# A streamed decoder layer on eight cores: each weight panel loaded by two transfers, rows 0 to 95 and rows 96 to 127

## The chip, the cores and the metric

The kernel runs as one program on the 8 NeuronCores of one Trainium2 chip. The metric is the device time of one execution, in microseconds (us), taken on the slowest core. The matrix engine (TensorE) is PE in the profile, its weight loads PEld, VectorE is DVE, ScalarE is ACT, GpSimd is POOL and SyncE is SP. SP's queue issues every transfer of this kernel.

## The reference, cut to what matters

One layer of a decoder trunk: a residual stream x of 256 positions by 2048 columns in float32, 16 learned positions ahead of it, and two token mixers in parallel behind one projection.

```
h   = RMSNorm(x)
z   = h @ W_in                                  # q, k, v, gates, low-rank factors
y_a = GLA(...) @ W_a                            # gated linear attention, chunked
y_b = MLA(...) @ W_b                            # latent attention, 16 heads
x   = x + (sigmoid(g_a) * y_a + sigmoid(g_b) * y_b) @ W_out
g, u = split(RMSNorm(x) @ W_gate_up);  x = x + (silu(g) * u) @ W_down     # hidden size 5632
```

All weights are float32 and are read once. Few rows stand against them, so the work per byte of weight is small.

## The kernel before

A core owns 64 of the 256 positions (a chunk of the sequence) and one half of the columns of the output, so two cores share a chunk, and no core talks to another. Each core streams all the weights that it needs from HBM, in one fixed order that is written out ahead of time (`ORDER`, made by `stream_order`): 268 panels. A panel is a block of 128 SBUF partitions by 2048 float32 values, 8 KB in each partition, 1 MB in all, and it lies contiguously in HBM. Three kinds are narrower: "LK" (640 KB), eight of "UK" (512 KB) and the four last ones, "END" (256 KB each).

The panels go through a ring of seven SBUF buffers, `raw[0]` to `raw[6]`; panel p goes into `raw[p % RAW]`. Each buffer has a semaphore of its own, `raw_in[p % RAW]`. A transfer adds 16 to it when all of it has landed, and every user of a panel waits for that in `landed`.

The ring is fed by `stream` on SP. Ahead of the transfer of panel p it waits for two things: the matrix engine has used panel p - 7 (`used`, the buffer is free), and panel p - 4 has landed (`UNDER_WAY = 4`, so at most four panels are on their way). Then it issues the transfer, line L350 of the profile. The wait for landing is recorded at L323, inside `landed`. Between the first panels SP also issues the inputs (x, the keys) and some small constant tables. Of these, the tables of cosines and sines and the attention mask have 64 rows, and so have the two stores of the output at the end (L379, 128 KB each, from `ys`).

The matrix engine takes most panels in `own_panel` (L1137): after `landed`, eight matmuls, each with a 64-column slice of activations as the loaded weights and 512 columns of the panel as the moving side. Panels named "C", "K", "UK" and "LK" go another way: ACT and DVE first split them into a high and a low part (L535, L848), and the matrix engine then makes three products of them (L1116, L1117, L1121). They all lie in the first 300 us. From about 400 us on the stream consists of the output projections and the feed-forward layer ("WO", "GU", "DN"), which all go through `own_panel`.

Of the kernel before, what the change touches and what calls it, by code (L numbers as in the profile page):

```python
# [36 lines left out]
P = 128  # L37
# [103 lines left out]
RAW = 7  # L141

UNDER_WAY = 4


TURNED_X = (2, 3, 5, 6)
# [11 lines left out]
def build(nc, x_keys, x_own, lk, uk, last_panel, panels, w2, gains, consts, out):  # L158
    ctx = ExitStack()
    with ctx:  # L160
        named = {}

        def s(name):
            if name not in named:
                named[name] = ctx.enter_context(nc.semaphore(name))
            return named[name]
# [5 lines left out]
        def put(name, shape, dt=F32, at=None):  # L172
            size = -(-4 * int(np.prod(shape[1:])) // 32) * 32
            if at is None:
                at = top[0]
                top[0] += size
            assert BASE + at + size <= nc.sbuf_usable_end, (name, BASE + at + size - nc.sbuf_usable_end)
            return nc.alloc_sbuf_tensor_at(name, list(shape), dt, offset=BASE + at)

        raw = [put(f"raw{k}", [P, PANEL]) for k in range(RAW)]  # L180
# [131 lines left out]
        raw_in = [s(f"raw_in{k}") for k in range(RAW)]  # L312
# [6 lines left out]
        def width(p):  # L319
            return WIDTH.get(ORDER[p][0], PANEL)  # L320

        def landed(engine, p):
            engine.wait_ge(raw_in[p % RAW], 16 * (p // RAW + 1))  # L323

        def high_of(p):
            name, j = ORDER[p]
# [4 lines left out]
        @block.sync  # L331
        def _(sp):
            taken_panels = [0]

            def stream(a, b):
                for p in range(a, b):
                    if p >= RAW:
                        sp.wait_ge(used, p - RAW + 1)
                        landed(sp, p - UNDER_WAY)
                    name, j = ORDER[p]  # L340
                    if name == "LK":
                        src = lk
                    elif name == "UK":
                        src = uk[j]
                    elif name == "END":
                        src = last_panel[END_PIECES[j]]
                    else:
                        src = panels[taken_panels[0]]
                        taken_panels[0] += 1
                    sp.dma_start(raw[p % RAW][:, 0:width(p)], src).then_inc(raw_in[p % RAW], 16)  # L350

            def const(t, name):
                sp.dma_start(t, consts[name]).then_inc(s(f"{name}_in"), 16)

            sp.dma_start(gain[:, :], gains).then_inc(s("gain_in"), 16)
            sp.dma_start(x2[:, :, :], x_own).then_inc(s("x2_in"), 16)
            stream(0, 1)
            const(ident[:, :], "ident")
            for half in range(2):
                f = slice(half * (D // 2), (half + 1) * (D // 2))  # L360
                for j, (k0, n) in enumerate(KEY_TILES):
                    if j == 2:
                        sp.wait_ge(s("x_zero"), 1)
                    sp.dma_start(xs[0:n, j, f], x_keys[k0:k0 + n, f]).then_inc(s(f"x_in{j}_{half}"), 16)
                stream(half + 1, half + 2)
            stream(3, 4)
            const(unfold[:, :], "unfold")
            sp.dma_start(w2s[ROPE:LK, :], w2).then_inc(s("w2_in"), 16)
            const(dup[:, :, :], "dup")
            for t, name in ((cos2, "cos2"), (sin2, "sin2")):  # L370
                sp.dma_start(t[0:T, :], consts[name][0:T, :]).then_inc(s(f"{name}_in"), 16)
            stream(4, RAW + 1)
            const(after[:, :], "after")
            const(rot2[:, :], "rot2")
            sp.dma_start(mask[0:T, :], consts["mask"][0:T, :]).then_inc(s("mask_in"), 16)
            stream(RAW + 1, PANELS)
            for c in range(2):
                sp.wait_ge(s(f"y_out{c}"), 1)
                sp.dma_start(out[:, c * 512:(c + 1) * 512], ys[:, c, :]).then_inc(s(f"out_done{c}"), 16)  # L379
            for c in range(2):  # L380
                sp.wait_ge(s(f"out_done{c}"), 16)
# [136 lines left out]
        def _(act):  # L518
# [10 lines left out]
            def split_to(p_last):  # L529
                while at_panel[0] < len(SPLIT) and SPLIT[at_panel[0]] <= p_last:  # L530
                    i, p = at_panel[0], SPLIT[at_panel[0]]
                    landed(act, p)
                    if i:
                        act.wait_ge(used, SPLIT[i - 2 if ORDER[p][0] == "UK" and ORDER[p][1] >= 2 else i - 1] + 1)
                    A(high_of(p), raw[p % RAW][:, 0:width(p)], ACT.Copy).then_inc(hi_done, 1)  # L535
                    at_panel[0] += 1
# [566 lines left out]
        def _(pe):  # L1103
# [21 lines left out]
            def own_panel(name, j, stationary, nk=2):  # L1125

                p, n = AT[name, j], BLOCK_OF[name, j]
                _, first, end = BLOCKS[n]
                cols = PANEL // nk
                if j == first and n >= 2:  # L1130
                    pe.wait_ge(s("evac"), n - 1)
                landed(pe, p)
                w = raw[p % RAW][:, :].rearrange("p (k c) -> p k c", k=nk)
                for k in range(0, nk, 2):
                    for c in range(cols // 512):
                        for d in range(2):
                            last = M(psum[d * T:(d + 1) * T, 2 * (n % 2) + c, :], stationary(nk * (j - first) + k + d, c),  # L1137
                                     w[:, k + d, c * 512:(c + 1) * 512], start=j == first and k == 0,
                                     stop=j == end - 1 and k == nk - 2 and name != "DN")
                last.then_inc(used, 1)  # L1140
# [510 lines left out]
```

## Time and profile before

| what | value |
|---|---|
| median of 3 runs | 874.27 us (854.35 to 877.35) |
| profiled execution, its own time | 852.82 us |
| span of the profiled execution, slowest core | 851.0 us (all cores 846.0 to 851.0 us) |
| PE busy | 679.7 us, 80% |
| ACT, DVE, POOL busy | 173.0, 148.1, 104.1 us |
| read from HBM by the core | 276.59 MB, 325 GB/s over the span |
| time that the packets of the transfer queue took, share of 16 engines | 97.8% |

The span runs from the first to the last instruction of the core that was slowest. Some 2 us of the execution's own time lie outside it. "DMA share" in the rows below is the mean busy share of the core's 16 DMA engines in a stretch; a packet is counted where it starts, so a short stretch can show a little over 1. PEclk is the granted clock of the matrix engine, 1.00 for full speed.

### The profile page before, as it was taken

What the parts mean: (1) busy time and instruction counts of PE and PEld (TensorE: products, weight loads), DVE (VectorE), ACT (ScalarE), POOL (GpSimd) and SP (SyncE); (2) the same over time, 40 slices, a digit from 0 to 9 for tenths busy, and PEclk for the clock granted to TensorE, in tenths of its full rate; (3) what the DMA queues carried; (4) which work ended last, traced back from release to release, by engine and by line L of the source; (5) the groups of instructions that cost most, each with busy time, mean ns of one, the idle gap of its engine ahead of it and who ended that gap; (6) DMA issues with size and microseconds to landing.
All of it is one profiled execution on the core that took longest, in us unless ns stands there. A gap on an engine that the chain in (4) does not pass through costs nothing.

```text
span 851.0 us, 8830 instructions; the slowest of 8 cores (846.0 to 851.0 us)
## 1 busy us (share of the span) xinstructions
PE 679.7 (80%) x3696; PEld 320.5 (38%) x3696; DVE 148.1 (17%) x198; ACT 173.0 (20%) x278; POOL 104.1 (12%) x116
## 2 busy tenths in 40 slices
PE   3999999999999999998656668666666766666665
PEld 1677657665646664345111114111111211211221
DVE  0545442312112323101011110000000000000000
ACT  1645242444224543331000010000000000000000
POOL 2045200026003457300000000000000000000000
PEclk9999999999999999999999999999999999999999
DMA  8999899999999999999999999999999999999996
GB/s 228 313 330 291 273 329 323 326 337 335 340 329 338 334 338 327 340 335 336 334 318 337 336 336 337 333 340 337 339 333 336 336 340 336 341 329 339 340 333 225
DMA packets 40519, 277.42 MB, mean 326 GB/s; under 512 B 4784, under 2 KB 5360, under 8 KB 7840
## 3 DMA queue, kind: packets, MB, share of 16 engines
q1 hardware_dynamic: 40480, 276.87, 97.8%
q8 instruction: 29, 0.48, 0.2%
q14 instruction: 10, 0.08, 0.0%
HBM read 276.59 MB, written 0.26 MB: 325 GB/s over the span
## 4 chain that ended last, share of the span: by engine, by line
DMA 56%; PE 42%; issue 0%; SPq 0%; POOL 0%; DVE 0%; ACT 0%; DVEq 0%; POOLq 0%; ACTq 0%
DMA raw<-in_panels 54%; PE psum L1137 19%; PE psum L1116 4%; PE psum L1121 4%; PE psum L1117 4%; DMA xs<-in_keys 2%; PE psum L1165 1%; PE psum L1150 1%; PE psum L1304 1%; PE psum L1252 1%; PE psum L1388 1%; PE psum L1184 1%; PE psum L1385 0%; PE psum L1305 0%; PE psum L1306 0%
## 5 line engine op out<-in xcount | busy, mean ns | idle before, releaser
L1137 PE MATMUL psum<-raw,xg 128*64 128x512 f32 x704 | 174.9, 620 | 90.2 <-DMA raw<-in_panels 90.2
L1137 PEld LDWEIGHTS psum<-raw,xg 128*64 128x64 f32 x704 | 46.9, 139 | 208.9 <-DMA raw<-in_panels 133.4
L1137 PE MATMUL psum<-raw,h_own 128*64 128x512 f32 x480 | 114.5, 619 | 10.5 <-DMA raw<-in_panels 10.5
L1137 PEld LDWEIGHTS psum<-raw,h_own 128*64 128x64 f32 x480 | 32.6, 140 | 68.1 <-issue 66.0
L1137 PE MATMUL psum<-raw,a 128*64 128x512 f32 x168 | 40.7, 604 | 21.7 <-DMA raw<-in_panels 21.7
L1116 PE MATMUL psum<-h_hi,whi 128*128 128x272 f32 (+1 forms) x208 | 53.7, 294 | 0.0
L1117 PE MATMUL psum<-h_lo,whi 128*128 128x272 f32 (+1 forms) x208 | 52.5, 287 | 0.0
L865 DVE SCALAR_TENSOR_TENSOR zs<-psum,r2d,zs 64x1024 f32<-64x1024 f32 x11 | 14.0, 1276 | 205.4 <-ACT zs L548 205.4
L848 DVE TENSOR_TENSOR wlo<-raw,whi 128x2048 fp32r<-128x2048 f32 (+2 forms) x21 | 39.3, 1870 | 59.9 <-ACT whi L535 59.7
L548 ACT ACTIVATE zs<-psum,r2d 64x1024 f32<-64x1024 f32 x11 | 12.2, 1110 | 183.9 <-PE psum L1137 183.9
L1137 PE MATMUL psum<-raw,om 128*64 128x512 f32 x128 | 31.0, 604 | 18.7 <-DMA raw<-in_panels 18.6
L1137 PE MATMUL psum<-raw,sa 128*64 128x512 f32 x128 | 31.0, 604 | 18.1 <-DMA raw<-in_panels 18.1
L863 DVE TENSOR_TENSOR zs<-psum,zs 64x1024 f32<-64x1024 f32 x13 | 15.8, 1216 | 141.1 <-ACT zs L548 141.1
L1116 PEld LDWEIGHTS psum<-h_hi,whi 128*128 128x128 f32 (+1 forms) x208 | 38.4, 185 | 4.9 <-issue 4.0
L1117 PEld LDWEIGHTS psum<-h_lo,whi 128*128 128x128 f32 (+1 forms) x208 | 38.5, 185 | 0.0
L535 ACT ACTIVATE whi<-raw 128x2048 fp32r<-128x2048 f32 (+2 forms) x21 | 32.6, 1551 | 22.7 <-PE psum L1121 19.5
L548 ACT ACTIVATE zs<-psum 64x1024 f32<-64x1024 f32 x13 | 13.3, 1020 | 104.6 <-PE psum L1137 100.0
L1137 PE MATMUL psum<-raw,og 128*64 128x512 f32 x128 | 29.9, 601 | 0.0
L1137 PEld LDWEIGHTS psum<-raw,a 128*64 128x64 f32 x168 | 10.4, 136 | 50.5 <-DMA raw<-in_panels 34.9
L1137 PE MATMUL psum<-raw,u 128*64 128x512 f32 x128 | 29.0, 595 | 0.0
L1121 PE MATMUL psum<-h_hi,wlo 128*128 128x272 f32 (+1 forms) x208 | 28.2, 287 | 0.0
L1121 PEld LDWEIGHTS psum<-h_hi,wlo 128*128 128x128 f32 (+1 forms) x208 | 26.8, 185 | 0.0
(232 smaller groups left out, 691.0 us busy)
## 6 DMA issues: line engine op xcount, KB each, us to landing
raw<-in_panels SPq DMA_DIRECT2D x255, 1024.0 KB, 12.3
raw<-in_uk SPq DMA_DIRECT2D x8, 512.0 KB, 9.5
xs<-in_keys SPq DMA_DIRECT2D x4, 512.0 KB, 15.4
raw<-in_end SPq DMA_DIRECT2D x4, 256.0 KB, 5.4
raw<-in_lk SPq DMA_DIRECT2D x1, 640.0 KB, 22.8
x<-in_own SPq DMA_DIRECT2D x1, 512.0 KB, 5.8
out<-ys SPq DMA_DIRECT2D x2, 128.0 KB, 2.3
xs<-in_keys SPq DMA_DIRECT2D x2, 64.0 KB, 16.0
```

What stands on the lines that cost most here:

```text
L535: A(high_of(p), raw[p % RAW][:, 0:width(p)], ACT.Copy).then_inc(hi_done, 1)
L548: A(o, psum[T:2 * T, 2 * (n % 2):2 * (n % 2) + banks, :], ACT.Copy, **({} if scale is None else {"scale": scale[T:2 * T, :]})).then_inc(s( ...
L848: V.tensor_tensor(wlo[p % RAW][:, 0:n], raw[p % RAW][:, 0:n], high_of(p).bitcast(F32), ALU.subtract).then_inc(lo_done, 1)
L863: V.tensor_tensor(o, even, o, ALU.add).then_inc(s("evac"), 1)
L865: V.scalar_tensor_tensor(o, even, scale[0:T, :], o, ALU.mult, ALU.add).then_inc(s("evac"), 1)
L1116: M(o, w, rhs_hi[:, k0 + k, :], start=start and k == 0, stop=False)
L1117: M(o, w, rhs_lo[:, k0 + k, :], start=False, stop=False)
L1121: last = M(psum[0:step, KEYS + c, 0:S], lo[:, k, c * step:(c + 1) * step], rhs_hi[:, k0 + k, :], start=False, stop=stop and k == nk - 1)
L1137: last = M(psum[d * T:(d + 1) * T, 2 * (n % 2) + c, :], stationary(nk * (j - first) + k + d, c), w[:, k + d, c * 512:(c + 1) * 512], start ...
L1150: last = TR(psum[:, TURN, t * T:(t + 1) * T], zs[:, t * P:(t + 1) * P], ident[0:T, 0:T])
L1165: last = TR(psum[:, TURNED_X[f % 4], k0:k0 + n], xs[0:n, j, f * P:(f + 1) * P], ident[0:n, 0:n])
L1184: last = M(psum[:, b, 0:S], w2s[ROPE:LK, t * P:(t + 1) * P], lr[ROPE:LK, :], start=True, stop=True)
```

## The change

Every panel is loaded by two transfers, both issued by SP one right behind the other. The first carries partitions 0 to 95 (768 KB of a 1 MB panel), the second partitions 96 to 127 (256 KB). Both add 16 to the same semaphore of the panel's buffer, so `landed` waits for 32 per use of the buffer. The order of the panels, the ring of seven, the rule of four panels on their way, and all that the other engines do are as they were. The length of the contiguous run in each row, 8 KB, stays too.

```diff
+UPPER = 96
...
         def landed(engine, p):
-            engine.wait_ge(raw_in[p % RAW], 16 * (p // RAW + 1))
+            engine.wait_ge(raw_in[p % RAW], 32 * (p // RAW + 1))
...
-                    sp.dma_start(raw[p % RAW][:, 0:width(p)], src).then_inc(raw_in[p % RAW], 16)
+                    for rows in (slice(0, UPPER), slice(UPPER, P)):
+                        sp.dma_start(raw[p % RAW][rows, 0:width(p)], src[rows, :]).then_inc(raw_in[p % RAW], 16)
```

## Rows read from the trace of the kernel before

**Rows 1.** The page: busy time, slices of the span, queues

```profile
PE 679.7 (80%) x3696; PEld 320.5 (38%) x3696; DVE 148.1 (17%) x198; ACT 173.0 (20%) x278; POOL 104.1 (12%) x116
...
DMA packets 40519, 277.42 MB, mean 326 GB/s; under 512 B 4784, under 2 KB 5360, under 8 KB 7840
...
q1 hardware_dynamic: 40480, 276.87, 97.8%
```

**Rows 2.** The page: chain that ended last, by engine and by line

```profile
DMA 56%; PE 42%; issue 0%; SPq 0%; POOL 0%; DVE 0%; ACT 0%; DVEq 0%; POOLq 0%; ACTq 0%
DMA raw<-in_panels 54%; PE psum L1137 19%; PE psum L1116 4%; PE psum L1121 4%; PE psum L1117 4%; DMA xs<-in_keys 2%; PE psum L1165 1%; PE psum L1150 1%; PE psum L1304 1%; PE psum L1252 1%; PE psum L1388 1%; PE psum L1184 1%; PE psum L1385 0%; PE psum L1305 0%; PE psum L1306 0%
```

**Rows 3.** Windows by stage: stretch, length, busy us by engine, PEclk, DMA share, GB/s

```profile
0.00:50.00 50.00, 35.40 (x176) 21.47 (x177) 16.31 (x26) 18.60 (x33) 10.02 (x19) 1.00 0.95 280
50.00:200.00 150.00, 149.06 (x952) 99.53 (x951) 57.81 (x71) 58.51 (x78) 30.45 (x30) 1.00 0.96 315
200.00:400.00 200.00, 197.94 (x1182) 108.34 (x1182) 42.35 (x64) 69.09 (x132) 60.57 (x67) 0.99 1.00 336
400.00:835.00 435.00, 288.40 (x1360) 88.75 (x1357) 30.32 (x35) 25.66 (x33) 3.09 (x2) 0.99 1.00 336
835.00:851.00 16.00, 8.89 (x38) 2.38 (x34) 1.28 (x2) 1.19 (x2) 0.00 (x0) 0.95 0.57 186
```

**Rows 4.** Waits of SP's queue over the whole span: us, times, longest

```profile
SPq L323 <- DMA raw<-in_panels: 576.1, 220, 4.0
SPq L350 <- PE psum L1121: 66.0, 17, 6.4
SPq L350 <- PE psum L1137: 55.4, 35, 2.6
```

**Rows 5.** Line L350: duration of its issues, ns min/median/max

```profile
L350 SPq DMA_DIRECT2D raw<-in_panels x255: 327/328/2137, 1.6 to 831.6; - x128
```

**Rows 6.** The page: transfers, KB each, us from issue to landing

```profile
raw<-in_panels SPq DMA_DIRECT2D x255, 1024.0 KB, 12.3
raw<-in_uk SPq DMA_DIRECT2D x8, 512.0 KB, 9.5
...
out<-ys SPq DMA_DIRECT2D x2, 128.0 KB, 2.3
...
gain<-in_gains SPq DMA_DIRECT2D x1, 28.0 KB, 1.9
```

**Rows 7.** Timeline from 700 us: two panels in the feed-forward stage

```profile
700.50 1.94 PE L1137 MATMUL psum<-raw,xg 128*64 128x512 f32 x8 [1.38 <-DMA raw<-in_panels]
700.51 3.09 SPq L350 DMA_DIRECT2D raw<-in_panels  x2
...
703.24 1.94 PE L1137 MATMUL psum<-raw,xg 128*64 128x512 f32 x8 [0.81 <-DMA raw<-in_panels]
```

**Rows 8.** Windows, short: loads alone; with 64-row loads among them; the output stores

```profile
20.00:21.50 1.50, 1.50 (x6) 0.80 (x6) 0.98 (x3) 0.97 (x2) 0.00 (x0) 1.00 1.06 421
26.00:28.50 2.50, 2.50 (x8) 0.30 (x4) 0.04 (x1) 0.00 (x0) 0.00 (x0) 1.00 1.07 213
849.50:850.00 0.50, 0.00 (x0) 0.00 (x0) 0.00 (x0) 0.00 (x0) 0.00 (x0) 0.50 0.93 213
```

**Rows 9.** Window around the first small load, 28 KB in 128 rows

```profile
1.50:2.50 1.00, 0.00 (x0) 0.00 (x0) 0.00 (x0) 0.51 (x1) 1.00 (x2) 1.00 0.18 33
```

## The prediction

> **What bounds the kernel now.** I read the page's busy line first. The matrix engine is busy for 679.7 of 851.0 us, and the packets of the transfer queue take 97.8% of the 16 DMA engines' time [rows 1]. The chain that ended last names a weight panel's transfer for 54% of the span [rows 2]. The windows by stage then show where which of the two binds [rows 3]. From 200 us to 835 us the DMA share is 1.00 and the rate 336 GB/s. From 50 to 200 us the matrix engine is busy for 149.06 of 150 us, and the DMA share is still 0.96 at 315 GB/s. SP's waits say the same: 576.1 us for a panel to land, and 66.0 + 55.4 us for a buffer that the matrix engine had not yet given back [rows 4]. Two panels of the feed-forward stage show the beat: 1.94 us of matmuls, then idle until the next panel has landed [rows 7].
>
> So the pace is that of the panels. A panel of 1.0486 MB at 336 GB/s takes 3.12 us, and at 315 GB/s 3.33 us. By bytes, 50 to 200 us hold 315 x 150 = 47.3 MB or 45.1 panels, and 200 to 835 us hold 336 x 635 = 213.4 MB or 203.5 panels. Everything that changes the time of a panel on the DMA engines is multiplied by about 200; nothing that happens on PE, DVE, ACT or POOL changes here.
>
> **What the change adds on SP.** 268 more issues, at 0.328 us each in the steady state [rows 5], are 88 us of SP's queue. SP waits for 576.1 us for landings, so it has that time. The second piece of a panel enters the queue 0.33 us later than the first, and behind it stands only the wait for the next panel. Three older panels, 9 us of work at 3.12 us each, are still under way at that moment (a panel lands 12.3 us after its issue, four beats of 3.12 us are 12.5 [rows 6]). That cover hides the issue. If it were gone, the cost would be 268 x 0.33 = 88 us. I cost it at nothing.
>
> **What it adds in packets.** The data rows stay as they are, 8 KB each. The packets under 512 B number 4784 now [rows 1], and each added transfer brings 16 more that report completion, one on each DMA engine. The nearest price is the first small load, 128 rows of 224 B with its 16 completions: 0.18 of 16 engines for 1.00 us is 2.9 us of engine time over 144 packets, 20 ns each [rows 9]. So an engine does 268 x 20 ns = 5 us more. Its bounds are 0 and 5 us; I take 5, since the engines have no free time from 200 us on.
>
> **What it does to the pace of a panel.** This is the term that decides. No transfer of 96 or of 32 rows stands in the trace, so I bound it by the rows nearest to it.
>
> The two output stores cover 64 rows each. In the half microsecond in which they run alone, the DMA engines are busy to 0.93 and yet move only 213 GB/s. Loads of 128 rows moved 421 GB/s at a share of 1.06 in a good stretch [rows 8]. So engines that are just as busy move half as much when the transfer covers only half of the rows. On the load side, the stretch from 26 to 28.5 us, where small tables of 64 rows are mixed with panels, also shows 213 GB/s at a share of 1.07 [rows 8]. Loads into few rows slow what runs beside them, and the DMA engines' busy time doesn't show it. That stretch has other small loads in it, so it supports the price without proving it.
>
> The second piece, 0.262 MB in 32 rows, I price at the 64-row rate: 0.262 / 213 GB/s = 1.23 us. At a full share the stores would have run at 213 / 0.93 = 229 GB/s, or 1.15 us for the piece. I take 1.2. The first piece, 0.786 MB in 96 rows, can't beat today's pace: 0.786 / 336 = 2.34 us. Its first 64 rows alone, at 213 GB/s, need 0.524 / 213 = 2.46 us, with the remaining 32 rows beside them. I take 2.4. If the two pieces follow one another, a panel takes 3.6 us, between 3.49 and 3.69, in place of 3.12. The lowest value is that nothing changes, 3.12 us. The highest is the whole panel at the 64-row rate, 1.0486 / 213 = 4.92 us. I take 3.6: every DMA engine works through its queue in order, and both pieces are spread over the same busy engines.
>
> The Trainium skill speaks against this change. "SBUF — State Buffer", section "Can I just issue two DMAs to hit both halves?", says that two concurrent transfers, one to partitions from 0 and one from 64, gained only 6% over one of them, since both use the same 16 engines. The same page, in "Door 1: The DMA port swizzle", gives 16 ports of 27.2 GB/s each, of which rows 0 to 63 reach eight and rows 64 to 127 the other eight. By that the first piece would take 0.524 / 218 = 2.41 us and the second 1.20 us, together 3.61 us; with 6% of overlap 3.40 us. That is an estimate from the page, and the 213 GB/s of the trace agrees with its 218.
>
> **The sum**, against the profiled execution's own 852.8 us. From 200 to 835 us: 203.5 x (3.60 - 3.12) = +97.5 us. From 50 to 200 us the matrix engine sets part of the pace: 45.1 x 3.60 = 162 us against 150, +12; it is 7 at 3.49, 16 at 3.69, and if the engine's own waits add to it in full 45.1 x 0.48 = 22. Up to 50 us some ten panels pass among other inputs, 0 to +5, I take 3. The last 16 us carry 3 MB: +1. Completions: +5. The sum is +118, which gives 971 us. The median of the three runs shown, 874.27 us, lies 21 us above the profiled execution; the sum says nothing of that spread, and I add nothing for it.
>
> **The rivals.**
>
> (a) Pieces of different panels run side by side. Four panels are under way, so a DMA engine that is early can be in the second piece of one panel while another is in the first piece of the next. A pace of 3.40 gives 203.5 x 0.28 = 57, plus 4, 2, 1 and 5: 922 us; at 3.25 it gives 26 + 0 + 1 + 1 + 5: 886 us. For it speaks that over a whole panel all rows get the same bytes as before. Against it speaks that SP issues a new panel only when one has landed, which keeps the engines in step.
>
> (b) The other side: not slower. The good stretch moved 421 / 1.06 = 397 GB/s per full share, 2.64 us for a panel [rows 8], against the 3.12 us at which panels come now [rows 3]. Those 0.48 us are time in which the DMA engines wait for the memory. If the waits that the two pieces cause fall into that time, the pace stays at 3.12 and only the completions are left: 853 to 858 us. It decides if the engines drift apart by over 1.2 us, the length of the second piece, so that work for all rows is always at hand. A gain has a place only from 50 to 200 us, where the share is 0.96 [rows 3]: 4% of 150 is 6 us, 847 us.
>
> (c) Worse: both pieces run at the narrow rate. At 4.92 us a panel the terms are 203.5 x 1.80 = 366, 45.1 x 4.92 - 150 = 72, 18, 5 and 5: 1319 us. It needs the engines to collide within the 96-row piece as they do in a 64-row transfer. A third of the way there, at 4.0 us, gives 203.5 x 0.88 = 179, plus 30, 9, 2 and 5: 1078 us. Against it speaks that 96 rows reach beyond the first 64.
>
> (d) The change does nothing of this, since the chip joins the two transfers: that looks like (b), 853 us.
>
> **How the numbers follow.** The forecast, pieces one after the other at 3.49 to 3.69 us, spans 940 to 1000 us: chance 0.53. Rival (a), 875 to 940: 0.18. Rivals (b) and (d), 845 to 860: 0.12. Rival (c), over 1000: 0.15, of which 0.04 lie above 1060. A gain of over 2%, for which no row speaks: 0.02. A measurement of this kernel can tell 2% from no change. The range from 880 to 1060 us leaves out 0.12 + 0.02 below and 0.04 above, and next to nothing of (a). Faster 0.02, same 0.12, slower 0.53 + 0.18 + 0.15 = 0.86. The likeliest is 971 us.
>
> **What the profile after would show.** The windows from 200 us on should show 291 GB/s (1.0486 / 3.6) with a DMA share that stays at 1.00, so each packet takes longer. L350 should be issued about 0.33 us at a time, twice for a panel, and SP's waits for a buffer (66.0 + 55.4 us) should shrink, since panels now come later than the matrix engine gives buffers back. The first pair of a panel should land about 14 us after its issue, four beats of 3.6. The matmuls of a panel in the feed-forward stage stay at 1.94 us, with idle time near 1.7 us ahead of them. If the rate stays at 336, (b) holds; near 310, (a); near 213, (c). The forecast is wrong if the engines drift apart within the four panels under way, or if 96 rows are dealt to them in a way that collides. It would also be too low if the matrix engine's longer idle time cost it its clock: at half speed 1.94 us become 3.9, above 3.6. The row of the stores shows 0.50 once the engine has stopped [rows 8]; over the waits between panels the clock is 0.99 [rows 3], so I leave that out.

## The result, and the profile after

The kernel with two transfers per panel took 1188.63 us (1185.67 to 1210.56, 6 runs); the kernel before took 875.04 us (854.35 to 882.11, 6 runs). An execution sometimes falls into a slower state, in which the cores of a die have a lower granted clock and take some per cent longer, whatever the kernel; the ratio of after to before, 1.388 with a 95% interval of 1.382 to 1.393, is taken from the executions outside it and so isn't that of the two medians. The forecast was slower, 971 us with a range of 880 to 1060 us. The direction was right, and the size wrong by more than the range: +118 us were forecast, and the profiled executions stand at 852.8 and 1185.7 us, +333 us.

The page of the kernel after, against [rows 1] and [rows 2]:

```profile
PE 822.0 (69%) x3696; PEld 357.7 (30%) x3696; DVE 151.8 (13%) x198; ACT 173.3 (15%) x278; POOL 110.2 (9%) x116
...
DMA packets 44809, 277.46 MB, mean 234 GB/s; under 512 B 9072, under 2 KB 9648, under 8 KB 12128
...
q1 hardware_dynamic: 44768, 276.88, 100.0%
...
DMA 91%; PE 5%; SPq 2%; issue 1%; ACT 0%; DVEq 0%; DVE 0%
```

The bytes are the same, and 9072 - 4784 = 4288 small packets were added, 268 x 16. That is what one completion on each of the 16 DMA engines would add for every second piece. The engines are as busy as before, 100.0% against 97.8%, and the rate over the span fell from 326 to 234 GB/s. The chain that ended last is now DMA for 91% of the span.

The windows by stage after, columns as in [rows 3]:

```profile
0.00:50.00 50.00, 31.78 (x140) 18.35 (x140) 14.03 (x25) 17.82 (x31) 6.79 (x17) 0.97 0.97 214
50.00:200.00 150.00, 123.52 (x742) 89.52 (x742) 47.07 (x59) 40.29 (x60) 28.60 (x20) 0.92 1.02 238
200.00:400.00 200.00, 170.19 (x932) 98.36 (x930) 41.65 (x48) 59.53 (x95) 45.10 (x44) 0.91 1.02 253
400.00:1165.00 765.00, 485.59 (x1844) 148.41 (x1844) 47.77 (x64) 54.43 (x91) 29.70 (x35) 0.81 1.01 233
```

A panel of 1.0486 MB takes 4.41, 4.14 and 4.50 us in the last three rows, where 3.60 was forecast and [rows 3] gave 3.33 and 3.12. From the share and the rate one also gets the mean time of one 8 KB row on its engine: 16 engines x share x 8.192 KB / rate. That is 0.39 us in [rows 3] and 16 x 1.01 x 8.192 / 233 = 0.57 us here. This quotient is used below for every run. A row took an engine 45% longer, and no engine was idle for it in the record. The trace also holds the time of every single row. From 450 to 760 us before, 70% of the 8 KB rows took 0.31 us, and the others longer. After, under 1% took so little, and the middle half lay between 0.51 and 0.57 us: it isn't that a few rows wait long, nearly all are slow.

Waits of SP's queue, the counterpart of [rows 4], and the issues, for [rows 5] and [rows 6]:

```profile
SPq L326 <- DMA raw<-in_panels: 901.4, 252, 5.0
...
SPq L354 <- PE psum L1125: 1.7, 4, 0.6
SPq L354 <- PE psum L1141: 1.5, 5, 0.4
```

```profile
L354 SPq DMA_DIRECT2D raw<-in_panels x510: 310/420/2334, 1.6 to 1161.6; - x170
```

```profile
raw<-in_panels SPq DMA_DIRECT2D x255, 768.0 KB, 9.3
raw<-in_panels SPq DMA_DIRECT2D x255, 256.0 KB, 17.1
```

SP still waits for 901 us for landings, so its issues, 0.42 us at the median, are hidden. Its waits for a buffer shrank from 121 to 3.2 us: the matrix engine now always gives buffers back in time. Both pieces count on one semaphore, so of the two landing times only the later one says when the panel was complete: 17.1 us, 3.8 beats of 4.50.

The timeline in the feed-forward stage, against [rows 7]:

```profile
799.80 3.59 PE L1141 MATMUL psum<-raw,xg 128*64 128x512 f32 x8 [2.21 <-DMA raw<-in_panels]
...
804.39 1.94 PE L1141 MATMUL psum<-raw,xg 128*64 128x512 f32 x8 [1.00 <-DMA raw<-in_panels]
...
809.12 2.87 PE L1141 MATMUL psum<-raw,xg 128*64 128x512 f32 x8 [2.79 <-DMA raw<-in_panels]
```

Some panels take 3.59 us in place of 1.94: the granted clock is 0.81 in the mean of this stage (0.99 in [rows 3]). Each still ends before the next panel is there: the waits ahead of them are for the DMA.

### The profile page after: what moved, and what is told of

The parts are those of the page before. It is cut to its first block, busy times and chain, and to the rows that moved or that the text cites. A ratio compares the mean times of both kernels' runs of the same rounds, so it can differ in the third digit from the quotient of the medians.

```text
span 1183.9 us, 9098 instructions; the slowest of 8 cores (1115.6 to 1183.9 us)
## 1 busy us (share of the span) xinstructions
PE 822.0 (69%) x3696; PEld 357.7 (30%) x3696; DVE 151.8 (13%) x198; ACT 173.3 (15%) x278; POOL 110.2 (9%) x116
## 2 busy tenths in 40 slices
DMA packets 44809, 277.46 MB, mean 234 GB/s; under 512 B 9072, under 2 KB 9648, under 8 KB 12128
## 4 chain that ended last, share of the span: by engine, by line
DMA 91%; PE 5%; SPq 2%; issue 1%; ACT 0%; DVEq 0%; DVE 0%
DMA raw<-in_panels 88%; PE psum L1141 3%; DMA raw<-in_lk 2%; SPq L354 2%; DMA raw<-in_uk 1%; PE psum L1308 0%; SPq L368 0%; PE psum L1120 0%; PE psum L1310 0%; PE psum L1309 0%; PE psum L1330 0%; PE psum L1121 0%; PE psum L1125 0%; PE psum L1333 0%; PE psum L1541 0%
## 5 line engine op out<-in xcount | busy, mean ns | idle before, releaser
L1141 PE MATMUL psum<-raw,xg 128*64 128x512 f32 x704 | 238.4, 812 | 158.6 <-DMA raw<-in_panels 158.6
L1120 PE MATMUL psum<-h_hi,whi 128*128 128x272 f32 (+1 forms) x208 | 64.3, 334 | 24.3 <-ACT whi L539 24.3
L1141 PE MATMUL psum<-raw,a 128*64 128x512 f32 x168 | 56.1, 803 | 35.2 <-DMA raw<-in_panels 35.2
L1121 PE MATMUL psum<-h_lo,whi 128*128 128x272 f32 (+1 forms) x208 | 62.2, 324 | 0.0
L1141 PE MATMUL psum<-raw,sa 128*64 128x512 f32 x128 | 41.4, 780 | 27.4 <-DMA raw<-in_panels 27.4
L1141 PE MATMUL psum<-raw,om 128*64 128x512 f32 x128 | 38.3, 728 | 25.7 <-DMA raw<-in_panels 25.0
L1120 PEld LDWEIGHTS psum<-h_hi,whi 128*128 128x128 f32 (+1 forms) x208 | 46.6, 224 | 30.2 <-ACT whi L539 17.1
L1121 PEld LDWEIGHTS psum<-h_lo,whi 128*128 128x128 f32 (+1 forms) x208 | 46.4, 223 | 0.0
L1154 PEld LDWEIGHTS psum<-ident,zs 64*128 64x128 f32 x252 | 20.0, 152 | 29.7 <-issue 20.3
L1154 PE MATMUL psum<-ident,zs 64*128 64x64 f32 x252 | 24.4, 243 | 6.3 <-DVE zs L869 6.0
## 6 DMA issues: line engine op xcount, KB each, us to landing
raw<-in_panels SPq DMA_DIRECT2D x255, 256.0 KB, 17.1
```

Of the source, the lines that this page charges most:

```text
L1120: M(o, w, rhs_hi[:, k0 + k, :], start=start and k == 0, stop=False)
L1121: M(o, w, rhs_lo[:, k0 + k, :], start=False, stop=False)
L1154: last = TR(psum[:, TURN, t * T:(t + 1) * T], zs[:, t * P:(t + 1) * P], ident[0:T, 0:T])
```

## The experiments

The experiments were run in three sets, each on one chip and each with the kernel before beside it (862.7 to 900.9 us; its lowest is 862.7, 864.1 and 863.0 us in the three sets: runs 1 to 3 with the 96-row run of 5, then run 4 with 7 and rows 0 to 63 of 5, then the rest). Windows and rates are those of each run's slowest core. The question after the result was where a panel's 4.50 us arise.

**1. Is it the number of transfers?** Two transfers of all 128 rows, each with half of the columns:

```diff
-                    for rows in (slice(0, UPPER), slice(UPPER, P)):
-                        sp.dma_start(raw[p % RAW][rows, 0:width(p)], src[rows, :])...
+                    for part in range(2):
+                        columns = slice(part * width(p) // 2, (part + 1) * width(p) // 2)
+                        sp.dma_start(raw[p % RAW][:, columns], src[:, columns])...
```

> Two transfers per panel as in the changed kernel, but each has all 128 rows and half of the columns (4 KB a row); nothing is left out. Theory 1, a cost of each added transfer: the changed kernel pays 4.45 - 3.12 = 1.3 us per panel for its second transfer, so this one pays it too: pace near 4.4 us a panel, about 1180 us. Theory 2, the rows that a transfer covers (how rows and DMA engines meet at the SBUF): all 128 rows are covered each time, the pace stays at 3.1 to 3.2 us, 855 to 880 us, and packets of 4 KB rise by no more than the small completions.

It took 884.76 to 921.19 us (median 887.23, 3 runs), some 2.5% over the kernel before. From 450 us on its rate is 329 GB/s, a panel in 3.19 us. Theory 1 is out: a second transfer costs less than 0.1 us a panel, rows of half the length included. The time lies some 5 us above the upper end that theory 2 gave.

```profile
450.00:850.00 400.00, 261.10 (x1198) 78.90 (x1194) 29.09 (x34) 23.50 (x30) 3.09 (x2) 0.98 1.00 329
```

**2. The cut at row 64.** `UPPER = 64`.

> The changed kernel with the cut at row 64: two transfers of 64 rows. Theory 1 (cost per transfer): as the changed kernel, about 1188 us. Theory 2a, the pieces run one after the other at the rate of the 64-row stores, 213 to 229 GB/s: 4.6 to 4.9 us a panel, 1230 to 1310 us. Theory 2b, pieces of different panels overlap as the engines drift apart: nearer to 4.4 us, about 1190 us.

Its two runs lie far apart, 1114.28 and 1210.34 us, so no finer verdict than "about as slow as the change" is drawn. The profiled one, the slower, gives 230 GB/s from 450 us on, 4.56 us a panel. Both runs lie below the 1230 us at which theory 2a starts, but 4.56 us is so near to its 4.6 that the fixed order of pieces isn't excluded. Theories 1 and 2b expect the same time, and this run doesn't part them.

**3. Which partitions?** The same two pieces of 64 rows, read from HBM in the same way, but written to every second partition:

```diff
+                    for part, rows in enumerate((slice(0, UPPER), slice(UPPER, P))):
+                        sp.dma_start(raw[p % RAW][part:P:2, 0:width(p)], src[rows, :])...
```

> As the run with two transfers of 64 rows, same reads from HBM in the same order, but the first goes to partitions 0, 2, 4, ... and the second to 1, 3, 5, ... (the panels' rows are laid out to match, so nothing is left out). Theory S, the loss lies on the SBUF side, in which partitions a transfer covers: spread over all 128 partitions, the pace is clearly better than with rows 0 to 63 and 64 to 127, 3.2 to 4.0 us, 870 to 1080 us. Theory H, the loss lies in how the rows are read from HBM or in the number of transfers: the time is that of the 64-row halves within 2%.

863.98 us (863.74 to 864.16, 4 runs), beside 862.70 to 886.78 us of the kernel before. The whole loss is gone, below even theory S's 870 us, with the number, the size, the order and the sources of the transfers those of run 2. The two windows, first the blocks of neighbours, then every second partition:

```profile
450.00:1090.00 640.00, 407.56 (x1546) 126.57 (x1542) 41.76 (x57) 46.18 (x77) 15.79 (x22) 0.80 1.02 230
```

```profile
450.00:835.00 385.00, 254.21 (x1188) 76.38 (x1190) 27.58 (x33) 22.48 (x29) 3.09 (x2) 1.00 1.00 339
```

The reader is to compare the last two numbers: a share of 1.02 moves 230 GB/s, a share of 1.00 moves 339. One row's time on its engine is 0.58 against 0.39 us. The reads from HBM are the same, so the loss lies on the side of SBUF.

**4. The same with four narrow transfers.** Once to partitions 0, 4, 8, ... and so on (`raw[p % RAW][part:P:4, ...]`), once to four blocks of 32 neighbours.

> Four transfers of 32 rows per panel, the first to partitions 0, 4, 8, ..., the next to 1, 5, 9, ... (rows laid out to match, nothing left out). Theory P, only the partitions that a transfer covers matter: each of the four reaches across all 128 partitions, so the time is near the kernel before, within 3%, in spite of four transfers. Theory N, narrow transfers and their completions cost by themselves: three added completions of 20 ns per engine and panel are 16 us, or more if the two-transfer run with columns (887 us) is a sign of a cost per transfer: 24 us for one added, 72 for three, about 930 us.

> Four transfers of 32 neighbouring rows per panel: 0 to 31, 32 to 63, 64 to 95, 96 to 127. Theory P: as bad as the two blocks of 64 (which cover the same half of the partitions for the same share of the time), 1110 to 1210 us. Theory R, what counts is how many rows a transfer has (a narrower one is worse still): over 1300 us. The contrast with the run of four spread transfers has equal counts, sizes and reads.

Spread: 870.46 us (870.42 and 870.49). Blocks: 1129.29 and 1162.79 us. Theory P holds for both. Three added transfers cost some 6 us against the lowest 864.13 us of the kernel before on that chip. Neither the 16 us of three completions at 20 ns each is there nor the 72 us of theory N, three times what run 1 had cost. The blocks aren't worse than halves, so it isn't the width of a transfer.

What blocks cost differs from core to core, though, and the time is that of the slowest. Two cores of the profiled execution with four blocks, core 3 and then core 6:

```profile
450.00:990.00 540.00, 352.31 (x1692) 117.51 (x1690) 40.71 (x49) 45.09 (x69) 13.46 (x20) 0.97 1.02 309
450.00:990.00 540.00, 337.67 (x1344) 109.84 (x1340) 35.79 (x44) 40.56 (x64) 13.86 (x20) 0.83 1.02 235
```

The same program moves 309 GB/s on one core and 235 on another, both at a share of 1.02. In run 2 the cores lie between 229 and 282 GB/s (450 to 1000 us), with the change only between 234 and 254 (450 to 1090 us). What decides it for a core isn't shown.

**5. One block at a time.** From the first WA panel on, only a part of each panel is loaded, the rest of those weights left out. First rows 0 to 95:

> The changed kernel up to panel 102; from the first WA panel on, rows 96 to 127 of each panel are not loaded (that quarter of the weights is whatever lay in the buffer), so the 96-row transfer stands alone. Theory A, as forecast, the 96-row piece costs 2.4 us and the loss sits elsewhere (the 32-row piece or the fixed cost of a transfer): rate near 327 GB/s from there on, the run 440 + 161 x 2.4 + 10 = about 840 us. Theory B, the engines collide within the 96-row piece itself: six rows per engine at the 0.55 us a row of the changed kernel, 3.3 us, 238 GB/s, the run about 980 us.

1000.11 us (999.61 and 1000.60), and this window, in which only 96-row transfers run:

```profile
450.00:960.00 510.00, 345.63 (x1694) 117.08 (x1692) 43.57 (x61) 47.79 (x79) 15.82 (x22) 0.99 1.01 242
```

0.786 MB / 242 GB/s = 3.25 us. A 96-row block needs more time than all 128 rows in one transfer, 3.12 us. If the first piece takes as long in the change, 4.50 - 3.25 = 1.25 us are left for the second. Theory B holds: six rows for each engine at 0.54 us. This run also clears the clock: PEclk is 0.99 here, and the DMA engines are as slow.

Then rows 0 to 63, and rows 32 to 95:

> From the first WA panel on only rows 0 to 63 are loaded (the other half of those weights is left out), so a 64-row block stands alone. If a row costs the same 0.54 us per engine as in the changed kernel: four rows, 2.2 us a panel, 243 GB/s. If the stores' 213 GB/s hold for loads: 2.46 us. If 64 rows of the lower half are worse than 96 (which reach into the upper half): below the 244 GB/s of the 96-row run. The matrix engine needs 1.94 us a panel, below all of these.

> As the run that loads only rows 0 to 63 from the first WA panel on, but the 64 neighbouring rows are 32 to 95 (the rest of those weights is left out). Theory M, the halves at row 64 matter: this block has 32 rows in each half, so the engines don't collide; the matrix engine's 1.94 us a panel set the pace (270 GB/s), the DMA share falls below 0.9 from 450 us on, and the run is some 30 us shorter than the 64-row one (893.57 us). Theory W, a block of 64 neighbouring rows is slow wherever it lies: the same time and a share of 1.0.

893.57 us (887.16 and 899.98) and 796.41 us (793.56 and 799.27). Both load 64 neighbouring rows. The window of each, rows 0 to 63 first:

```profile
450.00:850.00 400.00, 336.69 (x1678) 119.97 (x1677) 42.84 (x57) 47.24 (x77) 15.36 (x22) 0.99 1.01 207
```

```profile
450.00:770.00 320.00, 312.44 (x1665) 124.25 (x1666) 42.47 (x55) 47.12 (x77) 14.93 (x22) 0.99 0.80 263
```

With rows 0 to 63 the DMA engines are fully busy at 207 GB/s: 2.53 us a panel, 0.64 us for each row on its engine; the stores' 213 GB/s hold for loads within 3%. With rows 32 to 95 they are busy to 0.80, at 263 GB/s; a row takes 16 x 0.80 x 8.192 / 263 = 0.40 us, as in whole panels, and the matrix engine, busy for 312.44 of 320 us, sets the pace. Theory M holds. Against rows 0 to 63 the saving was 97 us, not the 30 expected. That figure had been worked out wrongly: 161 panels at 2.53 - 1.94 us would have given 95.

The single rows show it more plainly. Of the 8 KB rows from 450 to 760 us, 76% took 0.31 us with rows 32 to 95, 70% in run 3 on even and odd partitions and 68% in the spread run of 4, as against 70% before. In every other run with blocks, those below included, it was at most 1%. With rows 0 to 63 the median is 0.64 us, about twice 0.31. With rows 0 to 95 it is 0.54 us for nearly all, so rows 64 to 95, a third of them, are slow too. So the width isn't it and neighbourhood isn't it: a block that lies evenly on both sides of row 64 is quick, one that lies on one side is slow; one block of each kind was tried alone. The Trainium skill has this, "SBUF — State Buffer", section "Door 1: The DMA port swizzle": rows 0 to 63 reach eight of the 16 ports, rows 64 to 127 the other eight. By its 27.2 GB/s a port, rows 0 to 63 could have 218 GB/s; the trace gives 207.

**6. The cut at row 112.** `UPPER = 112`.

> The changed kernel with the cut at row 112. Theory F, a block's price is that of its rows below 64 (2.46 us) plus the second piece's (16 rows over a quarter of the way in, some 1.2 us): 3.7 us, about 1000 us. Theory B, in a block short of 128 rows all its rows are as slow as in the 96-row one (0.54 us a row and engine): seven rows 3.8 us, plus one row of the second piece, 0.6 us or more: 4.4 us or more, 1190 us or more.

1159.56 and 1183.27 us (median 1171.41), a rate of 241 GB/s from 450 us on, 4.35 us a panel:

```profile
450.00:1090.00 640.00, 403.33 (x1557) 123.52 (x1553) 37.32 (x42) 41.34 (x57) 6.45 (x8) 0.82 1.02 241
```

Theory F (3.7 us) is out. Theory B's 4.4 us and 1190 us were lower bounds, and the measured values lie a little under them. On the slowest core, 16 rows cut off cost about as much as 32 or 64.

**7. More panels on their way.** `UNDER_WAY = 7`.

> The changed kernel with UNDER_WAY = 7 in place of 4: up to seven panels may be on their way. If the rule of four keeps the DMA engines in step and so holds them from working on different pieces at the same time, the pace falls clearly, below 1130 us. If the engines share the way into SBUF whatever their place in the queue, the time stays within 2% of 1188 us.

1175.23 and 1195.19 us, within 2% of 1188. SP's queue now waits for buffers (528.0 us) rather than for landings (209.0 us), so more was under way, and nothing was gained:

```profile
SPq L354 <- PE psum L1141: 528.0, 233, 6.9
SPq L326 <- DMA raw<-in_panels: 209.0, 169, 2.9
```

Rival (a) of the forecast is out: a longer queue doesn't let the pieces fill each other's gaps.

**8. Every other panel split.**

```diff
+def pieces(p):
+    return (slice(0, UPPER), slice(UPPER, P)) if p % 2 else (slice(0, P),)
```

> Only every other panel is loaded as 96 and 32 rows, the rest in one transfer of 128. If each split panel costs its own 1.3 us and leaves its neighbours alone: halfway between before and after, some 1020 us. If a whole transfer under way beside the pieces fills what they leave idle: clearly below, under 980 us. If the pieces slow the whole transfers too: above 1060 us.

1247.81 and 1276.23 us (median 1262.02), both slower than each of the six runs with every panel split (1185.67 to 1210.56). The third case holds, by far more than its 1060 us. From 450 us on the rate is 221 GB/s:

```profile
450.00:1090.00 640.00, 402.34 (x1516) 123.05 (x1516) 41.05 (x58) 46.70 (x79) 20.05 (x27) 0.79 1.01 221
```

That is 4.74 us a panel. If the split ones took 4.50 us as in the change, the whole ones between them took 4.98 us, against 3.12 us when they are among their like. So the loss isn't a price of each split panel. The single rows settle who suffers: half of them belong to whole panels, and under 1% of all took 0.31 us. Transfers that are under way together slow each other, the whole ones too.

## Why the prediction was right and wrong

- **What bounds the kernel** was right. With 252 panels' worth of bytes between 50 and 1165 us, the time is the pace of the panels: 4.42 us on the mean, against 248.6 in 785 us before, 3.16 us.
- **SP's added issues cost nothing**: right. They took 0.42 us rather than 0.33, under 901 us of waits.
- **Completions, +5 us**: too high, of no weight. In run 4 three of them, with the transfers they belong to, cost near 6 us, or 8 ns each where 20 were taken.
- **The second piece, 1.2 us**: near, but not measured alone. The difference of the change and run 5 leaves 1.25 us; two rows for each engine at the 0.57 us of the change are 1.1.
- **The first piece, 2.4 us**: this step failed. Alone it measured 3.25 us (run 5). Its part on rows 0 to 63 was priced well, 2.46 us against 2.53. What was wrong is "with the remaining 32 rows beside them". The block took 0.72 us more than its first 64 rows alone, and its rows were slow throughout: six for each engine at 0.54 us, where 2.4 us means 0.40. The upper bound for the block, all of it at the 64-row rate, was 0.786 / 213 = 3.69 us, and the measured value lies about two thirds of the way there. I had chosen the lower end, taking rows 64 to 95 to go side by side with the others, for which no row spoke. The prediction did name this way of failing, 96 rows dealt to the engines so that they collide.
- **The sum** comes out near with the measured pace put in, which shows that the counts of panels were right and no more. 3.25 + 1.25 = 4.50 in place of 3.60 gives 203.5 x (4.50 - 3.12) = 281, 45.1 x 4.50 - 150 = 53, then some 14 up to 50 us and 3 at the end: 852.8 + 351 = 1204 us, against 1185.7 us measured. The rest is that the stretch from 200 to 400 us went at 4.14 us.
- **Rival (a)** fell with run 7, though one core of run 4 did go at its pace (309 GB/s are 3.39 us a panel, with four blocks); **(b)** and **(d)** with the result. **(c)** had the mechanism, engines that collide within the 96-row piece, at 0.15, with 1078 and 1319 us as its prices. The result lies between them, and the rate of 233 GB/s between the 291 forecast and the 213 of (c). Only 0.04 of the chances lay above 1060 us, the end of the range, for the reason that failed above.
- **The clock**, which I left out, did fall, to 0.81 from 400 us on. It isn't the cause: the DMA share is 1.01, the matrix engine waits for 310 us for panels, and run 5 has the slow transfers at a clock of 0.99.
- **The estimate of 3.61 us** for the panel, worked out from "SBUF — State Buffer" of the Trainium skill, section "Door 1: The DMA port swizzle", lets a block's rows on the two sides of row 64 go side by side, which is the step that failed; the trace has 4.50 us. That two transfers for the two halves gain little over one, 6% in its section "Can I just issue two DMAs to hit both halves?", the traces bear out: 230 GB/s in run 2 against 207 for rows 0 to 63 alone, 11% more. The same section holds that only one transfer over all 128 partitions reaches all 16 ports. Here the measurement differs: rows 32 to 95 alone moved 263 GB/s, above the 218 of eight ports. Two and four transfers over every second and fourth partition cost at most 1%.

**What stays open.** Shown is that the loss is on the side of SBUF, that it depends on which partitions a transfer covers, and that it also arises between transfers under way together. Not shown is why a row of a 96-row block takes 0.54 us rather than 0.31, and why cores differ so much in runs 2 and 4. One account would be this. An engine handles one row at a time (in the traces before and after, 16 rows are under way for some three quarters of the time), and two engines that want the same way into SBUF share it: 0.64 us a row in run 5 with rows 0 to 63, about twice 0.31. In whole panels each engine would have a way of its own. The Trainium skill's "DMA: Bandwidth & Descriptors", section "The descriptor swizzle", says so of transfers over 128 partitions: each engine writes one port. With 96, 112 or mixed row sets the engines would meet others' rows at times, 0.54 us a row in run 5 with 96 rows, 0.60 us in run 8. The account is argued, not shown. No trace names the engine of a row, so it doesn't say how the rows of a stepped transfer are dealt, and so why they never meet. It predicts that a 96-row block alone on its way would need as long as in the stream, which wasn't tried, nor was mixing whole panels with panels on even and odd partitions.

## What to carry to other kernels

If the transfers pace a kernel, cut a tile by columns, or by every n-th partition, but not into blocks of neighbouring partitions: the cuts into blocks cost 29 to 46% here, the other cuts 0 to 3%. A DMA share of 1.00 doesn't mean that the bytes flow. Divide the share by the rate, and compare the time of a row with that of a quiet stretch. And where a trace bounds an unknown transfer from both sides, ask what the lower value assumes of the rows that it takes to go alongside; here that assumption, not a price, carried the error.

## What the runs showed of the hardware that was not expected

- A transfer of 96 neighbouring rows (768 KB) takes as long as one of 128 (1 MB) in a stream of its like, or longer: 3.25 against 3.12 us on the slowest core.
- Cutting off 16 rows costs about as much as cutting off 64: 241 and 230 GB/s on the slowest cores of their profiled runs.
- Splitting half of the panels is worse than splitting all: 1247.81 us and more against 1210.56 and less.
- In whole panels 70% of the 8 KB rows take 0.31 us, in blocks on one side of row 64 or reaching unevenly over it at most 1%, while the share of the DMA engines is at 1.00 or just above in both.
- Cores that run the same program with four blocks a panel differ by a third: 309 and 235 GB/s.
- Four transfers of 32 rows per panel, spread over the partitions, run at 337 GB/s, whole panels at 336 [rows 3]:

```profile
450.00:830.00 380.00, 252.00 (x1176) 76.28 (x1176) 27.89 (x33) 22.43 (x29) 3.09 (x2) 1.00 1.00 337
```
